# Attention inside a decoder block: another order of VectorE's work within a tile, and swapped signs

**Trace summary.** The page is one execution under the profiler, slowest core; times in us unless marked ns, Lnnn a source line. Parts: engine busy times, 40 slices in busy tenths (PEclk is TensorE's granted clock), DMA queues, the critical chain, the costliest instruction groups (busy, mean ns, idle before and its releaser), DMA issues. The chain is left out here.

```text
span 1899.2 us, 22922 instructions
## 1 busy us (share of the span) xinstructions
PE 1727.1 (91%) x8515; PEld 1375.4 (72%) x8515; DVE 1061.3 (56%) x1211; ACT 849.1 (45%) x861; POOL 131.1 (7%) x179
## 2 busy tenths in 40 slices
PE   4999999999999998988887989959999999999970
PEld 3788888888986887866675879846677777777750
DVE  4343434341215103257775342669988888888856
ACT  5233424241211212135554020237777777777751
POOL 1200000000000000011110000010000000000005
PEclk9999999999999999989998989979999999999995
DMA  5722312223431233534434250179999999999947
GB/s 173 210 89 72 115 66 99 88 88 109 146 122 45 90 113 122 196 133 178 177 121 155 89 181 12 66 251 398 393 399 395 394 400 392 393 397 397 397 193 276
DMA packets 147070, 386.02 MB, mean 203 GB/s; under 512 B 11448, under 2 KB 70920, under 8 KB 142928
## 3 DMA queue, kind: packets, MB, share of 16 engines
q1 hardware_dynamic: 133760, 338.97, 48.0%
q0 software_dynamic: 8384, 29.63, 5.3%
q10 hardware_dynamic: 4880, 16.82, 2.2%
HBM read 317.96 MB, written 67.42 MB: 203 GB/s over the span
## 5 line engine op out<-in xcount | busy, mean ns | idle before, releaser
L1505 DVE TENSOR_TENSOR e_l<-e_raw,e_h 128x2048 fp32r<-128x2048 f32 x192 | 439.4, 2291 | 67.1 <-ACT e_h L1499 66.9
L1499 ACT ACTIVATE e_h<-e_raw 128x2048 fp32r<-128x2048 f32 x192 | 368.0, 1918 | 84.8 <-PE ps L1534 50.1
L196 PE MATMUL ps<-uh,w_h 128*128 128x512 f32 x1024 | 318.2, 392 | 21.2 <-DVE ul L838 13.5
L196 PE MATMUL ps<-ul,w_h 128*128 128x512 f32 x1024 | 317.1, 391 | 0.0
L196 PE MATMUL ps<-uh,w_l 128*128 128x512 f32 x1024 | 316.9, 391 | 0.0
L180 DVE TENSOR_TENSOR w_l<-w_raw,w_h 128x2048 fp32r<-128x2048 f32 x38 | 87.1, 2291 | 349.6 <-ACT w_h L176 349.6
L196 PEld LDWEIGHTS ps<-uh,w_h 128*128 128x128 f32 x1024 | 193.1, 189 | 63.1 <-issue 22.3
L196 PEld LDWEIGHTS ps<-ul,w_h 128*128 128x128 f32 x1024 | 193.5, 189 | 40.5
L196 PEld LDWEIGHTS ps<-uh,w_l 128*128 128x128 f32 x1024 | 193.4, 189 | 40.5
L1521 PE MATMUL ps<-e_h,e_xth 128*96 128x512 f32 x512 | 205.1, 401 | 5.8 <-DVE e_l L1505 2.7
L1521 PE MATMUL ps<-e_h,e_xtl 128*96 128x512 f32 x512 | 202.6, 396 | 0.0
(11 more groups left out here) (254 smaller groups left out, 2256.5 us busy)
## 6 DMA issues: line engine op xcount, KB each, us to landing
e_raw<-w_exp_gate SPq DMA_DIRECT2D x64, 1024.0 KB, 20.9
e_raw<-w_exp_up SPq DMA_DIRECT2D x64, 1024.0 KB, 20.8
e_raw<-w_exp_down SPq DMA_DIRECT2D x64, 1024.0 KB, 19.8
w_raw<-w_in SPq DMA_DIRECT2D x28, 1024.0 KB, 5.5
qk_d<-qk SPq DMA_DIRECT2D x16, 1024.0 KB, 4.1
at_qk<-qk_d SPq DMA_DIRECT2D x8, 2048.0 KB, 8.7
y_d<-e_y ACTq DMA_DIRECT2D x32, 384.0 KB, 6.4
y_d<-zeros POOLq DMA_DIRECT2D x22, 384.0 KB, 10.8
```

Source lines behind the costliest of these rows:

```text
L196: mm = pe.matmul(ps[:, h * HALF:(h + 1) * HALF], w[:, k, :], u[:, k, h * HALF:(h + 1) * HALF], start=first, stop=last)
L1499: act.activation(self.e_h[m % SPLIT][:, :, :], self.e_raw[slot][:, :, :], ACT.Copy).then_inc(self.e_hi[m % SPLIT], 1)
L1505: dve.tensor_tensor(self.e_l[slot][:, :, :], self.e_raw[slot][:, :, :], self.e_h[m % SPLIT][:, :, :].bitcast(F32), ALU.subtract).then_inc( ...
```

**Old kernel.**

| | before |
|---|---|
| time, median of 2 runs | 1901.45 us (1899.99 to 1902.91) |
| profiled execution | 1900.84 us, span 1899.2 us |
| attention stage, from the first scores to the start of the next stage | about 823 to 1010 us of the span |
| one head, from the bias-and-statistic of its first tile (916.15 us) to that of the next head (938.29 us) | 22.1 us |
| TensorE, VectorE, ScalarE busy in 869 to 915 us | 39.20, 34.66, 24.67 of 46 us |
| granted TensorE clock in 869 to 915 us | 0.96 |
| low parts waiting for the high parts, attention | 37.7 us in 23 waits |
| negation, reciprocal, in attention | 9.8 us each, 64 of each, 154 ns |

**Reference program.**

```python
for qb in range(S // Q_BLOCK):
    lo = qb * Q_BLOCK
    hi = lo + Q_BLOCK
    s = jnp.einsum('bqhd,bkhd->bhqk', q[:, lo:hi], k[:, :hi], preferred_element_type=jnp.float32) * scale
    s = s + c[:, :, lo:hi, None] - c[:, :, None, :hi]
    causal = jnp.arange(hi)[None, :] <= (lo + jnp.arange(Q_BLOCK))[:, None]
    s = jnp.where(causal, s, -jnp.inf)
    p = jax.nn.softmax(s, axis=-1)
    outs.append(jnp.einsum('bhqk,bkhd->bqhd', p.astype(v.dtype), v[:, :hi]))
```

**Change tried.** VectorE's step n now waits for the exponential of tile n-1 first, inverts that tile's row sum, adds the bias to tile n's scores with the statistic, then takes the low parts of tile n-3, and last scales tile n-1. The scores and the bias are produced with the opposite sign (the scale of the queries and the stored bias change sign, the mask adds a large positive number, the statistic is a minimum), and the exponential has scale -1 with the minimum as its bias, so the negation of the statistic is gone. The order of ScalarE's and TensorE's work stays.

```diff
-        SCALE = (1.0, HD ** -0.5)
+        SCALE = (1.0, -HD ** -0.5)
...
-                act.activation(bias[:, :], c_sum[:, :], ACT.Copy, scale=-1.0).then_inc(bias_out, 1)
+                act.activation(bias[:, :], c_sum[:, :], ACT.Copy).then_inc(bias_out, 1)
...
-                    act.wait_ge(negated, tiles * i + n + 1)
-                    act.activation(sb[n % SB][:, 0:keys], sb[n % SB][:, 0:keys], ACT.Exp,
-                                   bias=small[:, n % 2, 1:2], accum_out=small[:, n % 2, 2:3]).then_inc(exped, 1)
+                    act.wait_ge(least, tiles * i + n + 1)
+                    act.activation(sb[n % SB][:, 0:keys], sb[n % SB][:, 0:keys], ACT.Exp, scale=-1.0,
+                                   bias=small[:, n % 2, 0:1], accum_out=small[:, n % 2, 1:2]).then_inc(exped, 1)
...
-                def low(i, n, step_):
+                def low(i, n):
                     for st in of_tile[n]:
                         dve.wait_ge(hi, len(parts) * i + st + 1)
-                        if st == of_tile[n][-1]:
-                            scored(*step_)
                         dve.tensor_tensor(piece(pt_l, st), turned(st).rearrange("p (k q) -> p k q", q=P),
                                           piece(pt_h, st).bitcast(F32), ALU.subtract).then_inc(lo, 1)
 
                 def step(i, n):
-                    if tile := back(i, n, 3):
-                        low(*tile, (i, n))
-                    else:
-                        scored(i, n)
+                    before = back(i, n, 1)
+                    if before:
+                        i_, m = before
+                        dve.wait_ge(exped, tiles * i_ + m + 1)
+                    scored(i, n)
+                    if before:
+                        dve.reciprocal(small[:, m % 2, 2:3], small[:, m % 2, 1:2]).then_inc(inverted, 1)
                     if n < tiles:
                         c, keys = n // NT, (block_of(n) + 1) * P
                         dve.tensor_tensor_reduce(out=sb[n % SB][:, 0:keys], in0=k_.ps[n % 2][:, 0:keys],
-                                                 in1=bias[c][:, 0:keys], scale=1.0, scalar=NEG, op0=ALU.add,
-                                                 op1=ALU.max, accum_out=small[:, n % 2, 0:1]).then_inc(maxed, 1)
-                        dve.wait_ge(maxed, tiles * i + n + 1)
-                        dve.tensor_scalar(small[:, n % 2, 1:2], small[:, n % 2, 0:1], -1.0, None, ALU.mult)\
-                            .then_inc(negated, 1)
-                    if tile := back(i, n, 1):
-                        i_, m = tile
-                        b, keys = m % 2, (block_of(m) + 1) * P
-                        dve.wait_ge(exped, tiles * i_ + m + 1)
-                        dve.reciprocal(small[:, b, 3:4], small[:, b, 2:3]).then_inc(inverted, 1)
+                                                 in1=bias[c][:, 0:keys], scale=1.0, scalar=-NEG, op0=ALU.add,
+                                                 op1=ALU.min, accum_out=small[:, n % 2, 0:1]).then_inc(least, 1)
+                    if tile := back(i, n, 3):
+                        low(*tile)
+                    if before:
+                        keys = (block_of(m) + 1) * P
                         dve.wait_ge(inverted, tiles * i_ + m + 1)
-                        dve.tensor_scalar(sb[m % SB][:, 0:keys], sb[m % SB][:, 0:keys], small[:, b, 3:4], None,
+                        dve.tensor_scalar(sb[m % SB][:, 0:keys], sb[m % SB][:, 0:keys], small[:, m % 2, 2:3], None,
                                           ALU.mult).then_inc(scaled, 1)
                 steps(dve, step)
```

More of the change, by code:

```diff
@@ L893, in attention @@
         qk_in, v_in, bias_in, stored = k_.qk_in, k_.v_in, k_.bias_in, k_.o_stored
-        names = ("mask", "masked", "s_mm", "maxed", "negated", "exped", "inverted", "scaled", "t_mm", "hi", "lo", "pv_mm", "o_out")
-        masks, masked, s_mm, maxed, negated, exped, inverted, scaled, t_mm, hi, lo, pv_mm, o_out = (sem("at_" + n) for n in names)
+        names = ("mask", "masked", "s_mm", "least", "exped", "inverted", "scaled", "t_mm", "hi", "lo", "pv_mm", "o_out")
+        masks, masked, s_mm, least, exped, inverted, scaled, t_mm, hi, lo, pv_mm, o_out = (sem("at_" + n) for n in names)
         turns, tiles = NH // 2, 2 * NT
@@ L932, in load_qk @@
                 def load_qk(i, c):
-                    sp.wait_ge(maxed, tiles * i - tiles + NT * (c + 1))
+                    sp.wait_ge(least, tiles * i - tiles + NT * (c + 1))
                     k_.load_head_qk(sp, i, c)
@@ L957, in _ @@
                 pool.wait_ge(masks, 1)
-                pool.affine_select(out=mask[:, :], in_=mask[:, :], compare_op=ALU.is_ge, fill=NEG, base=0,
+                pool.affine_select(out=mask[:, :], in_=mask[:, :], compare_op=ALU.is_ge, fill=-NEG, base=0,
                                    pattern=[[-1, P]], channel_multiplier=1).then_inc(masks, 1)
@@ L967, in diagonal @@
                     else:
-                        pool.wait_ge(maxed, tiles * i + n)
+                        pool.wait_ge(least, tiles * i + n)
                     pool.tensor_tensor(block, block, mask[:, :], ALU.add).then_inc(masked, 1)
@@ L980, in scores @@
                         pe.wait_ge(qk_in[c], 16 * (i + 1))
-                    later(pe, maxed, tiles * i + n - 1)
+                    later(pe, least, tiles * i + n - 1)
                     queries = slice(qb * P, (qb + 1) * P)
```

**Outcome.** Change in run time: +3.9%.

| | before | after |
|---|---|---|
| time, median of 2 runs | 1901.45 us | 1975.96 us (1975.71 to 1976.21) |
| ratio, 95% interval | | 1.0394 (1.0367 to 1.0422) |
| span of the profiled execution | 1899.2 us | 1974.6 us |
| first to last head's first statistic (seven heads) | 825.87 to 985.71 us, 22.8 a head | 828.91 to 1051.04 us, 31.7 a head |

The change costs 74.5 us, 3.9%. From TensorE's first scores to the end of ScalarE's last copy of an output, attention takes 193.1 us in the trace before (823.66 to 1016.78) and 264.5 in the trace after (827.25 to 1091.75). That is 71.4 us more, so nearly all of the loss lies in attention. The first head is the shortest in both traces; the second to the seventh take 22.1 to 23.8 us before and 30.8 to 34.0 after.

A forecast was written before the change was run, and what follows sets the result against it. Attention was taken as a ring of three engines, paced by VectorE for a head's long tiles. A new chain through the exponential was to add 6.5 us a head, 52 us over eight heads; 1951 us expected, range 1930 to 1972.

The forecast's parts named there:

- VectorE's whole step would wait for the exponential: In attention, VectorE's whole step waits for the exponential, which ScalarE's unchanged order puts behind its copy of the transposed tile.
- one tile's step, from low part to low part: In attention, one tile's time between low parts on VectorE grows from 2.76 to 3.95 us, losing 1.2 us.
- a head goes from 22.1 to 28.6 us: In attention, each head's time was estimated to rise from 22.1 to 28.6 us.
- 6.5 us a head come from the chain: In attention, longer waits per tile and behind the value product together cost 6.5 us a head, 52 over eight heads.
- the one behind the large value product: The first exponential behind the value product, which overlapped the next statistic, now stands before it: about 1 us more.
- the scaling fits into the wait: On VectorE in attention, the scaling of 0.6 us fits into the wait for the exponential.
- the rest of the kernel stays: The stages outside attention stay as they were.
- The opposite case: In attention, the wait falls into VectorE's idle time; 64 negations of 0.15 us saved give 1892 us; within 2%: chance 0.17.

**Why the direction was right and the size was not.**

The kernel became 3.9% slower, 1901.45 to 1975.96 us, and the cause is one wait. VectorE now waits for the exponential of the tile before it adds the bias to the next tile's scores and takes the low parts. ScalarE takes that exponential only after it has copied the turned tile before, that copy waits for the transposes, and the transposes wait for VectorE's last low part. Before, VectorE's reciprocal and its bias-and-statistic ran beside this; now they stand behind it. The trace shows 125.6 us of waits of VectorE for the exponential, where there were none. With that wait and its reciprocal moved behind the low parts the kernel took 1898.43 us, with ScalarE's exponential ahead of its copy 1900.02 us, both beside 1900.19 of the kernel before: either one removes the loss. The loss has two parts. With TensorE kept busy by extra matmuls, at full clock in the middle heads, the kernel still took 1945.89 us, about 45 us over the kernel before; the other 30 us came with TensorE's lower clock.

- **That VectorE's whole step would wait for the exponential, through ScalarE's order: right.** Both runs above open the chain at one end, and each returns the time of before.
- **That one tile's step, from low part to low part, grows from 2.76 to 3.95 us by the durations of the trace before: right as long as TensorE keeps its clock.** With extra matmuls that held the granted clock at 1.00 it was 3.97 us; in the changed kernel itself it was 4.57. The prediction's own terms add up to 3.93. They leave out the 0.19 us from the end of the exponential's read-out to the start of the reciprocal, and count 0.16 us too much for the reciprocal and the statistic, which overlap.
- **That a head goes from 22.1 to 28.6 us: the step that failed.** The sum took TensorE's transposes, scores and value products at the durations of one head before, whose granted clock was 1.00, and had no term for a lower clock. The change makes TensorE wait 2.0 to 2.5 us again and again for low parts (61.4 us of such waits ahead of transposes, 20.3 before), and the granted clock of a middle head falls to 0.75. Seven transposes then take 1.75 us instead of 1.14, and the six score matmuls of a head's first tile 2.91 instead of 1.66. The third to the seventh head take 32.4 to 34.0 us, the mean of seven is 31.7. With the clock held by extra matmuls the mean was 28.5 us and the kernel took 1945.89 us, near the 1951 forecast. So the clock is worth about 3.2 us a head and about 30 of the 74.5 us; in the traces attention is 27.5 us shorter with the extra matmuls. The forecast range of 1930 to 1972 us ended just below the measured time for want of this term.
- **That 6.5 us a head come from the chain: near, and partly by luck.** At full clock, with the extra matmuls, the fifth head took 29.3 us where it took 22.1 before (34.0 in the changed kernel), 7.2 us more. But the first head grew by only 3.1 us, and all of attention by 44.4 us, where eight times 6.5 had given 52. That difference hid a part of the missing clock term. Within the fifth head the spread was another too: of the eight spacings from one statistic to the next, four grew by 1.1 to 1.5 us, three by 0.6 us or less, and the one behind the large value product by 1.0, as forecast. What the extra matmuls themselves add to these is not shown. The sum of 1901.45 and 52 is also 1953, not the 1951 that was forecast.
- **That the scaling fits into the wait: right.** It took 0.61 us right behind the low parts, and VectorE then still waited 2.21 us.
- **That the rest of the kernel stays: right.** Attention took 71.4 of the 75.4 us by which the profiled spans differ. Of the others 3.6 us lie ahead of attention, where the kernels differ only in signs, and 0.4 behind it.
- **The opposite case, that the early wait would fall into VectorE's idle time and only the negations count (1892 us): it did not come about.** VectorE's idle time before (37.7 us for the high parts in 23 waits, the longest 4.0 us) lay mostly behind the large value product, and 58 of 64 waits for the exponential became visible. The gain of up to 10 us from the negation was not seen either. With ScalarE's exponential ahead of its copy and no negation, the kernel took 1900.02 us beside 1900.19. The new order with the negation kept took 1983.44 us, 7.5 us over the full change, but at a lower clock in some heads as well. No run takes out the negation alone.

In the changed kernel the granted clock was 0.50 over the six score matmuls that took 2.91 us, and 1.00 before the change over the six that took 1.66. Between 938.0 and 943.5 us it was 1.00; then TensorE stood idle for 2.35 us, and from 945.7 to 951.3 us it was 0.50. Over the value product that followed it rose again.

The Trainium skill, page "TensorE: Matmul & The Clock Gate", Part 1, says that TensorE runs at 1.2 or 2.4 GHz, and that the slower clock is the default, which activity releases. The trace agrees with its two levels, 0.50 and 1.00. It agrees also that activity brings the clock back: 24 more matmuls a head raised the granted clock of a middle head from 0.75 to 1.00.

What stays open is how the 30 us split between transposes, scores and value products; the run with extra matmuls moves all three at once. The extra matmuls may also cost a little of their own, and each trace is of a single execution, so the 30 us are an estimate of what the clock took.

**What to carry to other kernels.**

Before an in-order engine waits earlier for a result, follow back what that result itself waits for, through the other engines' order; if the engine's own last output stands in that chain, everything behind the wait is added to the period. When a change puts new waits of some microseconds on TensorE, cost the matmuls on the chain at the lower clock too, as one term of the sum. Take the period over many turns of a loop, not over one.

**What the runs showed of the hardware that was not expected.**

Extra work on TensorE made the kernel faster: 192 matmuls of 512 columns that nothing reads, put into its waits, took it from 1975.96 to 1945.89 us, and the granted clock rose from 0.75 to 1.00 in the middle heads. Without them the clock fell again in every middle head: TensorE worked in short bursts and then waited 2.0 to 2.5 us for a low part.
